# The gated product of a mixture-of-experts block turned by VectorE in 32x32 blocks

**Trace summary.** The page is one execution under the profiler, slowest core; times in us unless marked ns, Lnnn a source line. Parts: engine busy times, 40 slices in busy tenths (PEclk is TensorE's granted clock), DMA queues, the critical chain, the costliest instruction groups (busy, mean ns, idle before and its releaser), DMA issues.

```text
span 1172.3 us, 17049 instructions
## 1 busy us (share of the span) xinstructions
PE 1075.3 (92%) x6970; PEld 528.1 (45%) x6970; DVE 457.9 (39%) x1060; ACT 253.1 (22%) x480; POOL 114.7 (10%) x215
## 2 busy tenths in 40 slices
PE   7999999999998999999989699999999999999930
PEld 4666665767754664555553233333333333333310
DVE  4799998370067752322443111111111111111127
ACT  4300112112553872321211010001000110001014
POOL 0000000000063000000320111111111111111000
PEclk9999999999997999999989899999999999999975
DMA  8121123004003013001988599998999999999949
GB/s 314 46 90 39 44 72 52 1 11 129 20 2 148 2 43 129 37 36 48 411 352 280 233 412 420 420 420 349 422 419 420 419 419 405 418 419 419 419 170 366
DMA packets 56081, 271.73 MB, mean 232 GB/s; under 512 B 9536, under 2 KB 14464, under 8 KB 31552
## 3 DMA queue, kind: packets, MB, share of 16 engines
q1 hardware_dynamic: 47536, 248.14, 53.7%
q0 software_dynamic: 6720, 17.86, 3.9%
q10 hardware_dynamic: 1744, 4.61, 1.0%
HBM read 251.20 MB, written 23.57 MB: 234 GB/s over the span
## 4 chain that ended last, share of the span: by engine, by line
PE 52%; DMA 21%; DVE 18%; ACT 4%; issue 2%; POOL 1%; SPq 1%; POOLq 0%; ACTq 0%; DVEq 0%
PE psB L1186 10%; PE psA L1158 9%; DMA arena<-hn_rows,ints 9%; DVE psC L1699 7%; DMA arena<-in_w_down 5%; DMA arena<-in_w_up 5%; PE psA L1008 5%; PE psB L1008 4%; PE psA L685 3%; PE psC L809 3%; PE psB L685 3%; PE psA L828 2%; PE psC L1143 2%; DMA arena<-expert_rows 1%; DVE arena L1699 1%
## 5 line engine op out<-in xcount | busy, mean ns | idle before, releaser
L1158 PE MATMUL psA<-arena 128*32 128x512 f32 x2688 | 296.4, 598 | 5.1 <-DMA arena<-in_w_up 3.0
L1158 PEld LDWEIGHTS psA<-arena 128*32 128x32 f32 x2688 | 85.8, 111 | 198.1 <-issue 194.3
L1186 PE MATMUL psB<-arena 128*32 128x512 f32 x1344 | 150.8, 600 | 3.5 <-DMA arena<-in_w_down 2.8
L685 PE MATMUL psA<-arena 128*128 128x360 f32 (+1 forms) x384 | 120.8, 474 | 7.4 <-DVE arena L1573 7.4
L2165 DVE TENSOR_TENSOR arena<-psA,arena 128x512 f32<-128x512 f32 x21 | 14.5, 692 | 274.0 <-issue 240.1
L685 PE MATMUL psB<-arena 128*128 128x360 f32 (+1 forms) x384 | 118.9, 468 | 0.0
L685 PEld LDWEIGHTS psA<-arena 128*128 128x128 f32 x384 | 73.4, 192 | 51.7 <-DMA arena<-in_w_cm 7.4
L685 PEld LDWEIGHTS psB<-arena 128*128 128x128 f32 x384 | 72.8, 190 | 43.5 <-issue 0.5
L1699 DVE SCALAR_TENSOR_TENSOR psC<-arena,params,psC 128x1024 f32<-128x1024 f32 x70 | 90.0, 1286 | 0.0
L1186 PEld LDWEIGHTS psB<-arena 128*32 128x32 f32 x1344 | 43.1, 111 | 95.6 <-issue 92.7
L2170 DVE SCALAR_TENSOR_TENSOR arena<-psB,phase_tables,arena 128x1024 f32<-128x1024 f32 x21 | 27.0, 1284 | 126.4 <-PE psB L1186 126.4
(11 more groups left out here) (433 smaller groups left out, 1165.5 us busy)
## 6 DMA issues: line engine op xcount, KB each, us to landing
arena<-in_w_gate SPq DMA_DIRECT2D x64, 1024.0 KB, 20.0
arena<-in_w_up SPq DMA_DIRECT2D x64, 1024.0 KB, 19.8
arena<-in_w_down SPq DMA_DIRECT2D x64, 1024.0 KB, 28.3
arena<-expert_rows SPq DMA_DIRECT2D x16, 512.0 KB, 10.4
arena<-in_w_cm SPq DMA_DIRECT2D x15, 512.0 KB, 3.6
arena<-in_xT SPq DMA_DIRECT2D x8, 544.0 KB, 8.3
arena<-in_w_out SPq DMA_DIRECT2D x1, 4096.0 KB, 12.3
arena<-in_x_rows SPq DMA_DIRECT2D x8, 512.0 KB, 7.6
```

Source lines behind the costliest of these rows:

```text
L685: mm = te.matmul(AB[j % 2][:, 512 * b:512 * b + hi - lo], wring[:, j % 4, k * P:(k + 1) * P], xn[:, k, lo:hi], start=(k == 0), stop=(k == ...
L1158: mm = te.matmul(psA[tile, m * FF:(m + 1) * FF], xgT[:, k, tile], (wg, wu)[m][o % RG][:, k, :], start=(k == 0), stop=(k == KT - 1))
L1186: mm = te.matmul(psB[tile, n * 512:(n + 1) * 512], hT[:, k * P + c * TW:k * P + c * TW + TW], w, start=(k == 0), stop=(k == 3))
```

**Old kernel.**

- time, three runs: 1173.5, 1177.1, 1178.69 us
- span of the profiled execution: 1172.3 us
- TensorE matmul (PE) busy: 1075.3 us, 92%
- VectorE (DVE) busy: 457.9 us, 39%
- ScalarE (ACT) busy: 253.1 us, 22%
- moved by DMA: 271.73 MB, mean 232 GB/s
- mean granted TensorE clock: 0.960 of full speed

**Task.**

```python
def expert_block(args):
    rows, e = args
    xb = hp[rows]
    a = xb @ p['moe_w_gate'][e]      # (rows, 1024) @ (1024, 512)
    v = xb @ p['moe_w_up'][e]
    return (jax.nn.silu(a) * v) @ p['moe_w_down'][e]   # (rows, 512) @ (512, 1024)
...
y = jnp.zeros((t + 1, d), out.dtype).at[row_tok].add(out * row_w[:, None].astype(out.dtype))
```

**Patch.** The transposes of the product on TensorE and the copy out of PSUM on ScalarE are taken out, with the semaphore `m_hte` between them. VectorE turns `hmid` into `hT` itself: 16 instructions per quad, each over 32 partitions and 128 columns (four blocks of 32x32), with a stride of four elements on the side that is read. They stand in VectorE's list between `multiplied(q)` and `rows_moved(q + 1)`, and wait for the end of `down(q - 1)`, as the copy did. TW = 32 and QT = 4.

```diff
-            def turn_product(q):
-                te.wait_ge(m_hm, q + 1)
-                if q:
-                    te.wait_ge(m_hte, q)
-                for k in range(4):
-                    mm = te.transpose(psA[:, 1024 + k * P:1024 + (k + 1) * P],
-                                      hmid.rearrange("p (m k) -> p k m", k=4)[:, k, :], ident)
-                mm.then_inc(m_ht, 1)
-
             def down(q):
-                te.wait_ge(m_hte, q + 1)
+                te.wait_ge(m_ht, q + 1)
...
-                turn_product(q)
                 if 2 <= q < 2 + 2 * NT:
                     spill_slots(q - 2)
...
-            def product_moved(q):
-                ac.wait_ge(m_ht, q + 1)
-                if q:
-                    ac.wait_ge(m_dn, DC * q)
-                ac.copy(hT, psA[:, 1024:1536]).then_inc(m_hte, 1)
...
-                product_moved(q)
...
+            def turn_product(q):
+
+                ve.wait_ge(m_hm, q + 1)
+                if q:
+                    ve.wait_ge(m_dn, DC * q)
+                blocks = hmid.rearrange("p (j i k) -> p j k i", j=QT, k=4)
+                turned = hT.rearrange("p (k c t) -> p c k t", k=4, c=QT)
+                for c in range(QT):
+                    for j in range(QT):
+                        last = ve.transpose(turned[j * TW:(j + 1) * TW, c], blocks[c * TW:(c + 1) * TW, j])
+                last.then_inc(m_ht, 1)
...
                 multiplied(q)
+                turn_product(q)
                 if q + 1 < NQ:
                     rows_moved(q + 1)
```

More of the change, by code:

```diff
@@ L416, in encoder_step @@
         indirect_go = sem("indirect_go")
-        m_xt, m_xte, m_gu, m_sil, m_hm, m_ht, m_hte, m_dn, m_dnA, m_dnD = (
-            sem(f"moe_{n}") for n in ("xT", "xT_moved", "gate_up", "silu", "product", "productT", "productT_moved",
-                                      "down", "rows_scaled_by_act", "rows_added_by_dve"))
+        m_xt, m_xte, m_gu, m_sil, m_hm, m_ht, m_dn, m_dnA, m_dnD = (
+            sem(f"moe_{n}") for n in ("xT", "xT_moved", "gate_up", "silu", "product", "productT", "down", "rows_scaled_by_act", "rows_added_by_dve"))
         v_w, v_x, v_xt, v_xte, v_gu, v_sil, v_hm, v_ht, v_hte, v_dn, v_dnA, v_dnD, v_os, v_idx = (
```

**Effect.** The kernel now needs 14.0% more time.

| | before | after |
|---|---|---|
| time, median | 1177.06 us (4 runs) | 1341.7 us (4 runs, 1339.03 to 1342.81) |
| ratio after to before | | 1.140, 95% interval 1.137 to 1.143 |
| span of the profiled execution | 1172.3 us | 1337.1 us |
| PE busy | 1075.3 us, 92% | 1101.2 us, 82% |
| DVE busy | 457.9 us, 39% | 587.8 us, 44% |

The kernel became 164.6 us slower, 82.7 us beyond the forecast of 1259 us. In the kernel after, L1157 is the matmul of `gate_up`, L1176 that of `down`, L1142 `turn_rows`, L2158 the new transposes, L2139 `rows_moved` and L2164 `rows_added`. The timeline of the kernel after, one step, answers to the earlier trace rows: start us, duration us, engine, line, operation, count, idle before and its releaser.

The account below looks back on a forecast made before the run. The prediction took TensorE, almost without a gap, and full DMA engines as close limits; 1177 us plus 88 for twenty stops, plus 2 for the last down, minus 8 of idle time gave 1259 us, range 1230 to 1298, slower 0.94.

Parts of the forecast that it names:

- The mechanism: Between down and gate/up: transposes wait for down, rows_moved follows them on VectorE; gate/up starts 4.4 us later, twenty steps 88 us.
- 3.8 us for 16: VectorE transposes after down: estimated 3.0 to 4.5 us from a 128x128 operation's 0.28 us length and 0.19 us spacing.
- a lower granted clock after each stop: TensorE after each stop behind down: this or slower transposes would take the time to 1298 us; not in the 1259 us.
- the sum: Whole kernel: 1177 + 88 + 2 - 8 = 1259 us, for stops, last down and returned idle time.
- 8 us of waits: Full stage: weights get more time to arrive, so about half of TensorE's idle time is given back, 8 us.
- The last down: End of the stage: it comes about 2.5 us later, entered as 2 us.
- The strongest way to the other side: Not slower: 16 transposes fit under down(q-1), only the removed 0.75 us times 21 counts, 1161 us; faster 0.03, same 0.03.
- 0.75 us a quad: TensorE, per quad: busy time of the four removed transposes, counted times 21 in the 1161 us case.

**Why the prediction had the direction right and the size wrong.**

The prediction said: the change is slower, 1259 us with a range from 1230 to 1298 us, because the transposes wait for the end of down, and rows_moved, the VectorE step that writes the input of the next gate/up, stands behind them, so that TensorE stops after every down. The time was 1341.7 us.

**The mechanism was right.** The main cause of the 164.6 us is the place of the transposes in VectorE's order, behind down and ahead of rows_moved: TensorE waited 153.6 us for rows_moved in 21 waits, up to 7.9 us each. With the same transposes put behind rows_moved and rows_added, the kernel took 1190.2 us; with a second place for the transposed product and with plain reads, so that the transposes ran under down, it took 1177.1 us, the time of before.

**The transposes were sized too small.** The prediction took 0.19 to 0.28 us each from a 128x128 VectorE operation of another kind, 3.8 us for 16. They took 6.49 us, 2.7 us more, which is 54 us over 20 steps. Two things were missing in the estimate. The read with a stride of four elements makes a 32x128 transpose 393 ns long instead of 302, as a kernel with plain reads showed (29 us faster). And each instruction goes to other partitions than the one ahead of it: in a run with single transposes added at the end, four strided ones took 1.23 us with the partitions kept and 1.60 us with rotating ones.

The second effect is stated, as a model, by the Trainium skill, "VectorE: DVE Perf Modes", section "Two Vector instructions with no wait between them": an instruction whose input or output starts in another group of 32 partitions than the last one's is held until all earlier ones have finished. The trace agrees: with the same partitions four transposes of 356 ns overlap in 1.23 us, and with rotating ones four of 390 to 392 ns take 1.60 us without overlap. The Trainium skill, "Vector Engine (DVE) Microarchitecture Reference", section "The reshape front-end and per-opcode configuration", says that the transpose sustains one element per cycle per lane. The runs fit a constant rate for plain reads (32 partitions by 32, 128 and 256 columns took 167, 267 and 401 ns, about 1.05 ns a column), but none shows the length of a cycle; the sentence says nothing of the strided read, which made 128 columns 91 ns longer (393 instead of 302).

**The clock was left to the edge of the range.** The prediction named a lower granted clock after each stop only as a way to 1298 us, as an alternative to slower transposes; both came together. The clock fell to 0.50 (1.2 GHz) in the stop and stayed there into the gate/up behind it, and it was 0.87 on average over that gate/up, whose 128 matmuls took 15.77 instead of 13.94 us in the step shown; the group of gate/up took 41.1 us more over the stage. With idle matmuls in the stop the clock stayed at 1.00 and gate/up took 13.94 us again. Those 41 us belonged in the sum. With the TensorE transposes kept and rows_moved merely made to wait for the end of down, stops grew by only 0.5 us, gate/up kept its length, and the kernel took 1188.6 us.

**What the longer steps gave back was sized too small, and the end too.** The forecast returned 8 us of waits; waits for rows and weights fell by 20 us (25.6 to 5.5). The last down waited 8.1 us instead of 0.8, 7 us more and not 2. Together: 54 + 41 - 12 + 5 is 88 us beyond the sum, beside a miss of 82.7 us; the other 5 us were not traced.

**The strongest way to the other side failed on a second count.** The prediction put it at 1161 us, if the transposes fitted under down, and trusted the single buffer hT for the transposed product to prevent it. With two such buffers they did fit, and the time was 1177.1 us and not 1161: the DMA queues, full at 420 GB/s, took back what TensorE had gained. With half the weights' transfers left out, on both sides, the kernel before took 1159.9 us and the one with hidden transposes 1148.2 us. So the removal shows only where the queues have room, and there it was worth less than the 16 us of the prediction's 0.75 us a quad: steps of 22.8 us became 22.3 us, and the quads as a whole 6.3 us shorter in the profiled executions.

**A second chain stood beside the one foreseen.** With the transposes moved behind rows_moved but left ahead of rows_added, the VectorE step that adds down's result, the kernel took 1320.3 us: the gather of the next rows starts behind rows_added, and TensorE waited 141.5 us for gathered rows. In the kernel after, where TensorE stood waiting for rows_moved, the wait for gathered rows was only 5.5 us.

One thing stays open. Why the kernel with the transposes last in each step is 13 us slower than before was read from its trace alone (about 9 us at the last down, 3.6 us in the second step, at the first gathered rows), and no run separates the two.

**What to carry to other kernels.**

Work that moves to an idle engine joins that engine's queue: look at what stands behind it there, and at which wait ends at the same moment, before counting what it frees. A stop of 6 to 8 us that a change added to TensorE here was paid twice, once as the stop and once as the matmuls behind it at the lower granted clock; look at the clock of a stop's neighbours in the trace before pricing it. And where TensorE and the DMA queues are both near full, as in this stage, time freed on one of them alone may be seen only after the other has room.

**What the runs showed of the hardware that was not expected.**

- A VectorE transpose of 128 partitions by 128 columns in 32x32 blocks took 280 ns, one of 32 partitions by 128 columns 267 ns. The change turns 128x512 elements in 16 instructions of 32 partitions that change place each time, with a strided read, and these took 6.49 us.
- The lowered clock fell on whatever TensorE did first after the stop: on gate/up (666 instead of 598 ns a matmul) with the stop behind down, and on turn_rows (406 instead of 294 ns) and down (670 instead of 600 ns) with the stop ahead of them.
- Shortening the stop from 7.58 to 6.14 us, by transposes with plain reads, left gate/up as slow as it was (669 ns a matmul).
